# Projections a and b of the second layer: units of values mixed among the units of queries and keys

## The chip, the cores and the metric
One core of one Trainium2 chip runs the whole program. The metric is the device time of one execution in microseconds (us). The kernel before took 4078.23 us, the median of three runs (4077.02 to 4082.18). All data are float32. A measurement of this kernel can tell a difference of about 0.2% (8.2 us) from no change.

## The reference, cut to what matters
The program computes two transformer-like blocks one after the other. The first block has two layers, and each layer mixes tokens in three ways (a: differential attention, b: grouped attention, c: neighbourhood attention). The change touches only the projections ahead of a and b, and of these only those of the second layer:

```python
qa, ka, va, ga, qb, kb, vb, gb, qn, kn, vn, gn = split_proj(h @ w_in[l])
qa = axial_rope(rms_norm(qa.reshape(b, s, A_HEADS, 2, A_DK), diff_q_norm[l]), row, col)
ka = axial_rope(rms_norm(ka.reshape(b, s, A_HEADS, 2, A_DK), diff_k_norm[l]), row, col)
va_all = jnp.concatenate([va.reshape(...), va_c], axis=1)          # no norm, no rope
qb = axial_rope(rms_norm(qb.reshape(b, s, B_HEADS, HEAD_DIM), gqa_q_norm[l]), row, col)
kb = axial_rope(rms_norm(kb.reshape(b, s, B_KV_HEADS, HEAD_DIM), gqa_k_norm[l]), row, col)
ya = (rms_norm(oa, diff_subln[l]) * (1 - lam_init)) * jax.nn.silu(ga)
yb = map_query_blocks(lambda q_blk: gqa_attend(q_blk, kb_all, vb_all), qb) * jax.nn.silu(gb)
```

So queries and keys need a norm and a rotation after the matmul, values need only the matmul, and the gates (of b and c here) need a Silu. There are 1024 tokens and 256 context tokens: ten tiles of 128 tokens. In the second layer the two context tiles need keys and values, and no queries.

## The kernel before
The program is a row of stages, and each ends with a meeting of all engines (`nc.Block()`). Of the second layer these matter here, in this order: the output projection of the first layer (`stage_out_turned`), projection a (`stage_project_turned` at `project("a", ...)`), attention a (`stage_diff`), projection b (the same function at `project("b", ...)`), attention b (`stage_grouped`).

A projection stage works through a list of units. A unit "heads" takes one tile of 128 tokens, multiplies it on TensorE with the weights of queries and keys (eight matmuls over the depth of 1024, each told as two in the trace, into one PSUM bank), and sends it down a chain: ScalarE squares (L742), VectorE sums per head (L803) and adds epsilon (L804), ScalarE takes Ln and Exp (L219, L220), VectorE does one Newton step (L223 to L226) and scales the bank into `nrm` (L810, which sends `normed`), GpSimd multiplies by the gain and rotates (L863 to L872, or only L859 for the context tiles; it sends `rotated`), TensorE transposes (L660), ScalarE keeps the result (L729). I number the units of heads h0 to h9 (h8 and h9 are the context tiles, with keys alone). A unit "copy" (c0 to c9) multiplies a tile with the weights of the values, and ScalarE copies the bank into `V` (L750, which sends `parts_out`).

The order before is h0 to h9, then c0 to c9. After each unit's matmuls TensorE's program holds the transposes of the head unit whose position is at least two units back (`LAG = 2`), and it waits there for `rotated`. The next matmuls are behind that wait: each engine runs its list in order. The PSUM bank of a unit is `banks[n % len(banks)]` by its position n in the list, and unit n waits in `bank_read` until unit n - len(banks) has been read (for heads by `normed`, for copies by `parts_out`). Projection a has four banks, `(0, 1, 6, 7)`; projection b has the default of two, `(0, 1)`. In the second layer h0 and h1 of projection a are already computed at the end of the stage ahead of it (`ahead` of 2), so its own matmuls begin with the third unit.

Weights come through a ring of two slots. Chunk 0 of a stage (queries and keys) and chunk 1 (values) are both in it when the stage begins or soon behind. When the last unit of a chunk is done (`final`), TensorE sends `spent`, and SyncE's queue loads the chunk after the next into that slot. In projection a the chunk that follows chunk 0 is the first gate chunk, which `stage_diff` multiplies right behind its first scores (L951, then L990).

Projection b carries a second job, the norm of attention a's output (`sub`, four spans in the second layer): ScalarE squares (L715), TensorE sums (`mean_square`, L649), VectorE `sub_mean` (L779), ScalarE's two roots (`sub_root`), VectorE `sub_scale` (five passes, L787 to L792) in the turns of h4 to h7. ScalarE's `sub_root` waits for the `sub_scale` before. Projection b also takes the Silu of the three gate rows of attention b (L756) in the turns of the copies c2, c3 and c4. Silu and Ln/Exp are in different function tables, and a switch is an `ACT_TABLE_LOAD`.

Of the kernel before, what the change touches and what calls it, by code (L numbers as in the profile page):

```python
# [22 lines left out]
KC = D // P  # L23
SEQ, CTX = 1024, 256
XT, CT = SEQ // P, CTX // P
NT = XT + CT
# [540 lines left out]
    return src, flat.rearrange("p (h d) -> p h d", d=src.shape[2])  # L567


def stage_project_turned(pr, hT, YT, plan, work, ada=None, gate=None, raw=None, silu=(), sub=None, spare=None, banks=(0, 1), ahead=0):  # L570

    nc, S, ps = pr.nc, pr.S, pr.ps
    i0 = pr.next_use
    flat = ps[:].rearrange("p b n -> p (b n)")
    units = [("heads", spec, t) for spec in plan["heads"] for t in spec["tiles"]]
    headed = [(n, spec, t) for n, (kind, spec, t) in enumerate(units)]
    nh_units = len(headed)
    units += [("copy", plan["copy"], t) for t in range(NT)]
    chunks = 1 + max(spec["chunk"] for kind, spec, what in units)
    first = {c: min(n for n, u in enumerate(units) if u[1]["chunk"] == c) for c in range(chunks)}  # L580
    final = {c: max(n for n, u in enumerate(units) if u[1]["chunk"] == c) for c in range(chunks)}
# [1 line left out]

    def bank_read(eng, n):

        if n < nh_units:
            eng.wait_ge(*S["normed"](n + 1))
        else:
            eng.wait_ge(*S["parts_out"](n - nh_units + 1))

    def span(spec, t):
        return spec["span"](t) if "span" in spec else (0, spec["n_heads"])
# [6 lines left out]
    cols = ps[:, 7, 0:4 * jobs].rearrange("p (b w) -> p b w", w=2)  # L599
    spreads = gate["n"] if gate else 0  # L600
    spans = sub["spans"] if sub else []
    with nc.Block() as block:
        @block.sync
        def _(sp):
# [18 lines left out]
        @block.tensor  # L623
        def _(pe):
            def modulation(a):
                pe.wait_ge(*S[f"ada_in_{a % 2}"](16 * (a // 2 + 1)))
                if a:
                    pe.wait_ge(*S["rows_kept"](a))
                modulation_rows(pe, ps[:, 6, 0:2 * P], ada["cs"], ada["w"][:, a % 2]).then_inc(*S["rows_done"].inc())

            def columns(a):
                pe.wait_ge(*S["rows_kept"](a + 1))
                for m in range(2):
                    mm = pe.matmul(cols[:, 2 * a + m, :], ada["row"][:, a % 2, m * P:(m + 1) * P], ada["rows"], start=True, stop=True)
                mm.then_inc(*S["cols_done"].inc())

            def spread_gate(i):
                pe.wait_ge(*S["diag_ready"](i + 1))
                if i >= 2:
                    pe.wait_ge(*S["gate_kept"](i - 1))  # L640
                pe.matmul(ps[:, 6 + i % 2, :], gate["one"], gate["diag"][:, i % 2].rearrange("p b n -> p (b n)"), start=True, stop=True)\
                  .then_inc(*S["gate_spread"].inc())

            def mean_square(i):
                c, lo, hi = spans[i]
                pe.wait_ge(*S["group_squares"](i + 1))
                if i >= 2:
                    pe.wait_ge(*S["group_v"](i - 1))
                pe.matmul(ps[:, 3 + 2 * (i % 2), 0:hi - lo], sub["halves"], sub["sq"][:, 0:hi - lo], start=True, stop=True)\  # L649
                  .then_inc(*S["sub_mean"].inc())  # L650

            def transposes(m):
                n, spec, t = headed[m]
                pe.wait_ge(*S["rotated"](m + 1))
                if m >= 2:
                    pe.wait_ge(*S["qkT_kept"](m - 1))
                b0, b1 = turned_blocks(spec, t)
                for b in range(b0, b1):
                    at = (b - b0) * P
                    mm = pe.transpose(ps[:, 2 + 2 * (m % 2) + at // BANK, at % BANK:at % BANK + P], rot[:, m % 2, b * P:(b + 1) * P],  # L660
                                      work["ident"])
                mm.then_inc(*S["qkT_ready"].inc())

            done = 0
            for n, (kind, spec, t) in enumerate(units):
                c = spec["chunk"]
                if n == first[c]:
                    pr.arrived(pe, i0 + c)
                w = pr.view(i0 + c)
                if n >= len(banks):  # L670
                    bank_read(pe, n - len(banks))
                for k in range(KC if n >= ahead else 0):
                    if kind == "heads":
                        lo, hi = (h * spec["dim"] for h in span(spec, t))
                    else:
                        lo, hi = spec["lo"], spec["hi"]
                    mm = pe.matmul(ps[:, banks[n % len(banks)], 0:hi - lo], hT[:, k, t * P:(t + 1) * P], w[:, k, lo:hi],  # L677
                                   start=(k == 0), stop=(k == KC - 1))
                if n < ahead:
                    pe.sem_inc(*S["proj_done"].inc())  # L680
                else:
                    mm.then_inc(*S["proj_done"].inc())
                if n == final[c]:

                    pe.wait_ge(*S["proj_done"](n + 1))
                    pe.sem_inc(pr.spent, 1)
                while done < nh_units and headed[done][0] <= n - LAG:
                    transposes(done)
                    done += 1
                if 1 <= n < 1 + len(spans):  # L690
                    mean_square(n - 1)
                if 2 <= n < 2 + jobs:
                    modulation(n - 2)
                if 3 <= n < 3 + jobs:
                    columns(n - 3)
                if nh_units <= n < nh_units + spreads:
                    spread_gate(n - nh_units)
            while done < nh_units:
                transposes(done)
                done += 1  # L700

        @block.scalar
        def _(act):
# [30 lines left out]
            for n, (kind, spec, t) in enumerate(units):  # L734
                act.wait_ge(*S["proj_done"](n + 1))
                if kind == "heads":
                    m = n
                    h0, h1 = span(spec, t)
                    nh, w = h1 - h0, (h1 - h0) * spec["dim"]
                    if m >= 2:  # L740
                        act.wait_ge(*S["v_ready"](m - 1))
                    act.activation(sq[:, m % 2, 0:w], ps[:, banks[n % len(banks)], 0:w], ACT.Square).then_inc(*S["squares"].inc())  # L742
                    act.wait_ge(*S["v_ready"](m + 1))
                    pr.rsqrt_act(act, step, st[:, m % 2, 1, 0:nh], st[:, m % 2, 0, 0:nh]).then_inc(*S["e_ready"].inc())
                    if m < len(spans):
                        sub_square(m)
                    if 3 <= m < 3 + len(spans):
                        sub_root(m - 3)
                else:
                    act.activation(spec["dst"][:, t, :], ps[:, banks[n % len(banks)], 0:spec["hi"] - spec["lo"]], ACT.Copy)\  # L750
                       .then_inc(*S["parts_out"].inc())
                    if 2 <= t < 2 + len(silu):
                        if raw:
                            act.wait_ge(*S["gates_in"](16))
                        y = silu[t - 2]
                        act.activation(y, y, ACT.Silu)  # L756
                while kept < nh_units and headed[kept][0] <= n - LAG:
                    keep(kept)
                    kept += 1
# [2196 lines left out]
def layer(pr, l, io, T, const, x_src, ctx_src, dst, nx, loads, lead=None):  # L2956

    nc, S = pr.nc, pr.S
    hT, YT, small, mod = (T[k] for k in ("hT", "YT", "small", "mod"))
    last = l == LAYERS - 1  # L2960
# [27 lines left out]
    def small_work(w, name):  # L2988
# [7 lines left out]
                   "gain": [(gains[:, 0, 0:DIFF_D], 0, 8), (gains[:, 1, 0:DIFF_D], 8, 16)], "places": twice_place,  # L2996
                   "rope": rope_a, "tiles": every}],
        "copy": {"chunk": 1, "lo": 0, "hi": 256, "dst": V}}, 2 * BANK, True, banks=lambda sb: (0, 1, 6, 7),
        ahead=lambda sb: 2 if last else 0)
    with s, ExitStack() as w:  # L3000
        sb = lambda nm, shape: w.enter_context(nc.sbuf_tensor(f"{nm}_a_{l}", shape, F32))
        later = YT[:, 2:KC, :].rearrange("p k n -> p (k n)")
# [2 lines left out]
        with ExitStack() as v:  # L3005
            three = v.enter_context(nc.sbuf_tensor(f"PT_a_{l}", [P, 3, NT, P], F32))
            PT = [three[:, 0], three[:, 1], three[:, 2], later[:, 5 * NT * P:6 * NT * P].rearrange("p (b n) -> p b n", b=NT)]
            work = {"st": v.enter_context(nc.sbuf_tensor(f"stat_a_{l}", [P, 4, 8], F32)),
                    "rb": v.enter_context(nc.sbuf_tensor(f"rb_a_{l}", [P, 2, P], F32)),
                    "ro": v.enter_context(nc.sbuf_tensor(f"ro_a_{l}", [P, 2, 2 * P], F32))}  # L3010
# [16 lines left out]
    width = pieces[-1][1]  # L3027

    def norm_of_a(sb):
# [9 lines left out]
                   "gain": [(gains[:, 2, :], 0, BH), (gains[:, 3, :], BH, 8)], "places": plain_place(HD),  # L3039
                   "rope": rope_b, "tiles": every}],  # L3040
        "copy": {"chunk": 1, "lo": 0, "hi": 128, "dst": V}}, BANK, True,
        raw=lambda sb: (YT[:, 2:KC, 0:width], io["spill"][:, 2:KC, 0:width]), sub=norm_of_a,
        silu=lambda sb: [YT[:, k, 0:pieces[-1][1]] for k in range(2, 5)], **({} if last else {"ada": modulate}))
    with s, ExitStack() as w:
        sb = lambda nm, shape: w.enter_context(nc.sbuf_tensor(f"{nm}_b_{l}", shape, F32))
# [6 lines left out]
    gate = outer.enter_context(nc.sbuf_tensor(f"gate_{l}", [P, 2, D], F32))  # L3052
# [216 lines left out]
```

## Time and profile before

| what | us |
|---|---|
| median of 3 runs | 4078.23 |
| lowest, highest run | 4077.02, 4082.18 |
| the profiled execution's own time | 4075.55 |
| its span | 4073.8 |
| TensorE busy in the span | 3827.2 (94%) |
| projection a of the second layer | 1278.73 to 1383.63 (104.90) |
| projection b of the second layer | 1647.89 to 1748.99 (101.10) |

Times inside the span count from its start. The stage times run from a stage's first matmul to the first matmul of the next stage. TensorE's busy time is that of matmuls, whose ends are modelled; the next unit starts up to 0.17 us before the shown end of the one before, so lengths of units are best read from start to start. The profiled execution's own time is 2.68 us below the median.

### The profile page before, as it was taken

To read this page: it belongs to the slowest core of one execution; us is meant where nothing else is said; L and a number is where in the kernel's file an instruction comes from. 1 tells how busy PE (TensorE), PEld (TensorE's weight loads), DVE (VectorE), ACT (ScalarE), POOL (GpSimd) and SP (SyncE) were. 2 spreads that over 40 slices of the span, in tenths; PEclk is the share of its full clock that TensorE was granted. 3 is DMA by queue.
4 is the path that set the end of the run, shared out by engine and by line. 5 is a ranking of instruction groups with operands and counts; after the bars stand their busy time and mean duration, and the time that the engine had idled before them with its cause. 6 is when DMAs were issued, how large, how long until landed. Compare 5 with 4: busy or idle time off the path is not lost. (4 is left out here: it accounts for less than half of the span.)

```text
span 4073.8 us, 50392 instructions
## 1 busy us (share of the span) xinstructions
PE 3827.2 (94%) x19168; PEld 2358.4 (58%) x19168; DVE 2013.0 (49%) x4126; ACT 1284.9 (32%) x2389; POOL 701.4 (17%) x868
## 2 busy tenths in 40 slices
PE   5999998999999999899999999999878999999998
PEld 3655556765744655477566446656455487448843
DVE  3377455632634477456334312554355444664466
ACT  3244325522612344255234213442622211001100
POOL 2400240011003200500200000214032000430043
PEclk9999999999999999899999999999998999999999
DMA  4101240001021110100011301000000322452244
GB/s 178 44 19 37 95 156 19 2 16 69 6 73 60 47 40 18 64 17 2 16 69 53 93 11 42 21 1 21 21 21 32 104 83 84 172 187 93 83 165 155
DMA packets 108942, 253.69 MB, mean 62 GB/s; under 512 B 5201, under 2 KB 33873, under 8 KB 108321
## 3 DMA queue, kind: packets, MB, share of 16 engines
q1 hardware_dynamic: 102624, 230.28, 16.2%
q10 hardware_dynamic: 4816, 14.16, 0.9%
q0 software_dynamic: 1264, 6.04, 0.4%
q8 instruction: 155, 2.54, 0.3%
q14 instruction: 83, 0.67, 0.1%
HBM read 223.20 MB, written 27.26 MB: 61 GB/s over the span
## 5 line engine op out<-in xcount | busy, mean ns | idle before, releaser
L677 PE MATMUL ps<-ring,hT 128*128 128x384 f32 (+3 forms) x2176 | 675.8, 468 | 14.1 <-PEq L268 6.1
L677 PEld LDWEIGHTS ps<-ring,hT 128*128 128x128 f32 x2176 | 388.9, 195 | 261.6 <-issue 136.9
L1092 DVE TENSOR_REDUCE stat_a<-ps 128x1 f32<-128x1280 f32 (+1 forms) x144 | 196.6, 1368 | 181.2 <-PE ps L951 181.1
L990 PE MATMUL ps<-hT,ring 128*128 128x512 f32 (+1 forms) x640 | 280.2, 551 | 0.0
L1607 PE MATMUL ps<-ring,YT 128*128 128x512 f32 x576 | 250.2, 592 | 1.3 <-PEq L1369 1.3
L1032 ACT ACTIVATE YT<-ps,stat_a 128x1280 f32<-128x1280 f32 (+1 forms) x144 | 177.6, 1233 | 199.7 <-DVE stat_a L1092 197.7
L2009 ACT ACTIVATE hid<-hid 128x1024 f32<-128x1024 f32 x32 | 33.8, 1057 | 548.9 <-DVE hid L2089 548.9
L2029 POOL TENSOR_TENSOR Wd<-ring 128x512 f32<-128x512 f32 x64 | 85.1, 1330 | 677.0 <-DMA ring<-in_w_down 608.8
L1987 PE MATMUL ps<-Wd,const 128*128 128x512 f32 x384 | 185.9, 593 | 0.1
L1607 PEld LDWEIGHTS ps<-ring,YT 128*128 128x128 f32 x576 | 108.1, 190 | 131.4 <-issue 131.4
L1966 PE MATMUL ps<-Hc,Wu 128*128 128x256 f32 x768 | 171.1, 379 | 2.1 <-DVE Wu L2058 2.1
L1966 PEld LDWEIGHTS ps<-Hc,Wu 128*128 128x128 f32 x768 | 145.8, 190 | 22.3 <-DVE Wu L2058 2.5
L441 PE MATMUL ps<-ring,hT 128*128 128x512 f32 (+1 forms) x416 | 150.7, 521 | 1.9 <-PEq L1569 1.6
L1191 PE MATMUL ps<-qk_b 64*128 64x512 f32 (+1 forms) x600 | 128.7, 562 | 20.8 <-ACT P_b L1266 18.8
L1987 PE MATMUL ps<-ring,hid 128*128 128x512 f32 x256 | 133.3, 602 | 11.0 <-PE ps L1987 4.3
L1221 PE MATMUL ps<-const,P_b 128*128 128x128 f32 x984 | 137.9, 279 | 1.2 <-DVE YT L1131 0.9
L961 PEld LDWEIGHTS ps<-const,YT 128*128 128x128 f32 x656 | 69.1, 142 | 120.7 <-issue 105.1
L1256 ACT ACTIVATE PT_b<-ps 128x512 f32<-128x512 f32 x150 | 84.7, 596 | 171.6 <-PE ps L1221 171.5
L1266 ACT ACTIVATE P_b<-ps,stat_b 128x1280 f32<-128x1280 f32 (+1 forms) x108 | 132.8, 1235 | 6.4 <-DVE stat_b L1306 6.4
L1966 PE MATMUL ps<-hT,ring 128*128 128x256 f32 x512 | 120.9, 391 | 12.3 <-DVE hT L2108 6.6
L990 PEld LDWEIGHTS ps<-hT,ring 128*128 128x128 f32 x640 | 106.3, 191 | 40.1 <-issue 37.7
L2200 PE MATMUL ps<-hT,ring 128*128 128x348 f32 (+1 forms) x384 | 129.4, 466 | 0.0
(455 smaller groups left out, 6855.5 us busy)
## 6 DMA issues: line engine op xcount, KB each, us to landing
ring<-in_w_down SPq DMA_DIRECT2D x32, 2048.0 KB, 7.9
ring<-in_w_up SPq DMA_DIRECT2D x16, 2048.0 KB, 8.4
ring<-in_w_in SPq DMA_DIRECT2D x14, 2048.0 KB, 8.0
adaw_b<-in_w_ada SPq DMA_DIRECT2D x16, 1024.0 KB, 5.2
ring<-in_w_out SPq DMA_DIRECT2D x6, 2048.0 KB, 8.0
ring<-in_w_in SPq DMA_DIRECT2D x6, 1536.0 KB, 7.0
gates<-const SPq DMA_DIRECT2D x32, 256.0 KB, 2.5
x<-res SPq DMA_DIRECT2D x16, 512.0 KB, 2.9
```

What stands on the lines that cost most here:

```text
L441: mm = pe.matmul(ps[:, n % 2, 0:width], hT[:, k, t * P:(t + 1) * P], w[:, k, :], start=(k == 0), stop=(k == KC - 1))
L677: mm = pe.matmul(ps[:, banks[n % len(banks)], 0:hi - lo], hT[:, k, t * P:(t + 1) * P], w[:, k, lo:hi], start=(k == 0), stop=(k == KC - 1))
L990: mm = pe.matmul(ps[:, GB, 0:hi - lo], pr.view(i0 + c)[:, k, b % 4 * P:(b % 4 + 1) * P], hT[:, k, lo:hi], start=(k == 0), stop=(k == KC - 1))
L1032: act.activation(dst, scored_at(i, m), ACT.Exp, bias=st[:, i % 4, m:m + 1], accum_out=st[:, i % 4, 2 + m:3 + m])\
L1092: dve.tensor_reduce(st[:, i % 4, m:m + 1], scored_at(i, m), AX, ALU.max, negate=True)\
L1191: return pe.matmul(flat[:, at:at + width], qk[r, u["qb"], u["qt"] * P:(u["qt"] + 1) * P], qk[r, u["kb"], key:key + width], start=True, sto ...
L1221: mm = pe.transpose(ps[:, bank, (i - lo) * P:(i - lo + 1) * P], Pb[:, p % 2, e, b * P:(b + 1) * P], ident)
L1266: act.activation(Pb[:, p % 2, e, 0:nk[p] * P], scored_at(p, e), ACT.Exp, bias=st[:, p % 4, e:e + 1], accum_out=st[:, p % 4, 2 + e:3 + e]). ...
L1607: mm = pe.matmul(ps[:, 2 * (m % 2) + h, :], YT[:, k, t * P:(t + 1) * P], w[:, k, :], start=(k == 0), stop=(k == KC - 1))
L1966: mm = pe.matmul(up_at(n, x), a[:, k, :], b[:, k, :], start=(k == 0), stop=(k == 3))
L1987: mm = pe.matmul(ps[:, down_bank(pair, x), :], a, b, start=(j == 0), stop=(j == PAIRS - 1))
L2200: mm = pe.matmul(ps[:, dense_bank(u), 0:hi - lo], w[:, k, (b % 4) * P:(b % 4 + 1) * P], hT[:, k, lo:hi], start=(k == 0), stop=(k == KC - 1))
```

## The change
`stage_project_turned` gets a parameter `mixed`. If it is set, the list of units is h0 h1 c0 h2 c1 h3 c2 h4 c3 h5 c4 h6 c5 h7 c6 h8 c7 h9 c8 c9. All that went by position in the list (which unit is the m-th head, which wait frees a bank, when the `sub` job's sums are issued) now goes by look-up tables. The Silus of the gates are moved to the last two copies: one behind c8, two behind c9. `mixed` is set for projections a and b of the second layer alone; without it the order is that of before.

```diff
+    heads = [("heads", spec, t) for spec in plan["heads"] for t in spec["tiles"]]
+    copies = [("copy", plan["copy"], t) for t in range(NT)]
+    nh_units = len(heads)
+    if mixed:
+        units = heads[0:2] + [u for pair in zip(copies, heads[2:]) for u in pair] + copies[nh_units - 2:]
+    else:
+        units = heads + copies
+    headed = [(n, spec, t) for n, (kind, spec, t) in enumerate(units) if kind == "heads"]
+    order = {n: m for m, (n, spec, t) in enumerate(headed)}
+    others = {n: m for m, n in enumerate(n for n in range(len(units)) if n not in order)}
...
     def bank_read(eng, n):
 
-        if n < nh_units:
-            eng.wait_ge(*S["normed"](n + 1))
+        if n in order:
+            eng.wait_ge(*S["normed"](order[n] + 1))
         else:
-            eng.wait_ge(*S["parts_out"](n - nh_units + 1))
+            eng.wait_ge(*S["parts_out"](others[n] + 1))
...
+    turns = {NT - 2: silu[0:1], NT - 1: silu[1:]} if mixed else {2 + i: [y] for i, y in enumerate(silu)}
...
-                if 1 <= n < 1 + len(spans):
-                    mean_square(n - 1)
+                if 1 <= order.get(n, 0) < 1 + len(spans):
+                    mean_square(order[n] - 1)
...
-                    m = n
+                    m = order[n]
...
-                    if 2 <= t < 2 + len(silu):
+                    for y in turns.get(t, ()):
                         if raw:
                             act.wait_ge(*S["gates_in"](16))
-                        y = silu[t - 2]
                         act.activation(y, y, ACT.Silu)
...
-        ahead=lambda sb: 2 if last else 0)
+        ahead=lambda sb: 2 if last else 0, mixed=lambda sb: last)
...
+        mixed=lambda sb: last, raw=lambda sb: (YT[:, 2:KC, 0:width], io["spill"][:, 2:KC, 0:width]), sub=norm_of_a,
```

## Rows read from the trace of the kernel before
**Rows 1.** Busy time of each engine, granted clock, DMA; the two stages.
```profile
1278.73:1383.63 104.90, 94.78 (x360) 64.12 (x361) 36.42 (x70) 23.23 (x51) 57.74 (x76) 0.97 0.06 21
1647.89:1748.99 101.10, 88.50 (x362) 54.30 (x363) 45.84 (x94) 31.51 (x71) 56.49 (x62) 0.95 0.16 58
```
**Rows 2.** Waits of TensorE in a, then b: us, times, longest.
```profile
PE ps L660 <- POOL rot_a L872: 9.2, 3, 4.8
...
PE ps L660 <- POOL rot_b L872: 9.1, 2, 5.4
```
**Rows 3.** Timeline of TensorE, projection a: start, length, instructions, [idle before].
```profile
1290.64 1.96 PE L660 MATMUL ps<-const,rot_a 128*128 128x128 f32 x8 [4.80 <-POOL rot_a L872]
...
1300.11 1.04 PE L660 MATMUL ps<-const,rot_a 128*128 128x128 f32 x8
1300.99 7.03 PE L677 MATMUL ps<-ring,hT 128*128 128x512 f32 x16
...
1344.51 1.26 PE L660 MATMUL ps<-const,rot_a 128*128 128x128 f32 x8 [3.40 <-POOL rot_a L872]
...
1350.58 0.60 PE L660 MATMUL ps<-const,rot_a 128*128 128x128 f32 x4
...
1354.91 27.79 PE L677 MATMUL ps<-ring,hT 128*128 128x256 f32 x128
```
**Rows 4.** Timeline of projection a: h0's square, begin and end of its rotation.
```profile
1279.69 0.60 ACT L742 ACTIVATE sq_a<-ps 128x512 f32<-128x512 f32 x1
...
1283.44 1.41 POOL L863 TENSOR_TENSOR nrm_a<-nrm_a,small 128x256 f32<-128x256 f32 x2 [164.82 <-DVE nrm_a L810]
...
1287.79 2.79 POOL L872 TENSOR_TENSOR rot_a<-nrm_a,tmp_a 128x256 f32<-128x256 f32 x4
```
**Rows 5.** Timeline of TensorE, projection b.
```profile
1661.70 1.02 PE L649 MATMUL ps<-sub_sq_b,const 128*128 128x512 f32 x2
1662.56 7.03 PE L677 MATMUL ps<-ring,hT 128*128 128x512 f32 x16
1669.42 0.60 PE L660 MATMUL ps<-const,rot_b 128*128 128x128 f32 x4
...
1677.59 0.60 PE L660 MATMUL ps<-const,rot_b 128*128 128x128 f32 x4
...
1727.74 1.11 PE L660 MATMUL ps<-const,rot_b 128*128 128x128 f32 x4 [3.67 <-POOL rot_b L872]
...
1731.59 0.27 PE L660 MATMUL ps<-const,rot_b 128*128 128x128 f32 x1
...
1733.59 14.46 PE L677 MATMUL ps<-ring,hT 128*128 128x128 f32 x128
```
**Rows 6.** Timeline of VectorE, projection b: banks of h1, h3 and h8 read.
```profile
1666.22 0.69 DVE L810 TENSOR_TENSOR nrm_b<-ps,st_b 128x512 f32<-128x512 f32 x1
...
1680.70 0.69 DVE L810 TENSOR_TENSOR nrm_b<-ps,st_b 128x512 f32<-128x512 f32 x1
...
1728.13 0.29 DVE L810 TENSOR_TENSOR nrm_b<-ps,st_b 128x128 f32<-128x128 f32 x1
```
**Rows 7.** Timeline of GpSimd, projection b: h0's rotation ends, h7's begins.
```profile
1664.75 1.42 POOL L872 TENSOR_TENSOR rot_b<-nrm_b,tmp_b 128x384 f32<-128x384 f32 x2
...
1720.31 2.23 POOL L863 TENSOR_TENSOR nrm_b<-nrm_b,small 128x384 f32<-128x384 f32 x2 [2.83 <-DVE nrm_b L810]
```
**Rows 8.** Timeline of ScalarE, projection b: squares of h3, h5, h6; table, Silu.
```profile
1677.79 0.60 ACT L742 ACTIVATE sq_b<-ps 128x512 f32<-128x512 f32 x1 [5.04 <-PE ps L677]
...
1696.19 0.59 ACT L742 ACTIVATE sq_b<-ps 128x512 f32<-128x512 f32 x1
...
1706.42 0.59 ACT L742 ACTIVATE sq_b<-ps 128x512 f32<-128x512 f32 x1
...
1735.88 1.28 ACT L756 ACT_TABLE_LOAD   x1
1737.17 1.06 ACT L756 ACTIVATE YT<-YT 128x1024 f32<-128x1024 f32 x1
```
**Rows 9.** Weight chunks of 2 MB on the page: us from issue to landing.
```profile
ring<-in_w_in SPq DMA_DIRECT2D x14, 2048.0 KB, 8.0
```

More of the change, by code:

```diff
@@ L567, in plain, with stage_project_turned @@
     return src, flat.rearrange("p (h d) -> p h d", d=src.shape[2])
-def stage_project_turned(pr, hT, YT, plan, work, ada=None, gate=None, raw=None, silu=(), sub=None, spare=None, banks=(0, 1), ahead=0):
+def stage_project_turned(pr, hT, YT, plan, work, ada=None, gate=None, raw=None, silu=(), sub=None, spare=None, banks=(0, 1), ahead=0, mixed=False):
     nc, S, ps = pr.nc, pr.S, pr.ps
@@ L574, in stage_project_turned @@
     flat = ps[:].rearrange("p b n -> p (b n)")
[L575 to L578, printed above, removed]
+    heads = [("heads", spec, t) for spec in plan["heads"] for t in spec["tiles"]]
[8 more added lines that the diff above has]
+    others = {n: m for m, n in enumerate(n for n in range(len(units)) if n not in order)}
     chunks = 1 + max(spec["chunk"] for kind, spec, what in units)
@@ L3041, in layer @@
         "copy": {"chunk": 1, "lo": 0, "hi": 128, "dst": V}}, BANK, True,
-        raw=lambda sb: (YT[:, 2:KC, 0:width], io["spill"][:, 2:KC, 0:width]), sub=norm_of_a,
+        mixed=lambda sb: last, raw=lambda sb: (YT[:, 2:KC, 0:width], io["spill"][:, 2:KC, 0:width]), sub=norm_of_a,
         silu=lambda sb: [YT[:, k, 0:pieces[-1][1]] for k in range(2, 5)], **({} if last else {"ada": modulate}))
```

## The prediction, made before the changed kernel was run
> **What bounds the kernel now.** I read three views in this order. First the busy time of both stages by themselves [rows 1]: TensorE works 94.78 of 104.90 us in projection a and 88.50 of 101.10 us in b, so it sets the length of both, and 10.1 and 12.6 us of idle time are the most that a better filling can return, beside what the clock loses (the mean granted clock is 0.97 and 0.95, that is at most 0.03 x 104.9 = 3.1 and 0.05 x 101.1 = 5.1 us of lost work in stretches at 1.2 instead of 2.4 GHz). Then TensorE's waits [rows 2]: 9.2 us in a and 9.1 us in b are spent at the transposes, for GpSimd's rotation. Then the timelines, to see where these waits lie. In a the largest, 4.80 us, is for the first head's rotation [rows 3]: h2 is done at 1290.64 - 4.80 = 1285.84, the rotation ends at 1287.79 + 2.79 = 1290.58 [rows 4]. The next large one, 3.40 us at 1344.51 [rows 3], lies at the end of the heads, where the context tiles' units are short. Each is followed by a slow stretch: the transposes at 1290.64 and the next at 1300.11 are 9.47 us apart, where transposes and unit take 0.88 + 6.86 = 7.74 (1300.11 to 1300.99 [rows 3]; 1662.56 to 1669.42 [rows 5]), so 1.73 us are lost; 1344.51 to 1350.58 is 6.07 us instead of 0.88 + 3.45, 1.74 us lost. The copies are the reserve that the change wants to use: 27.79 / 8 = 3.45 us each in a, 14.46 / 8 = 1.79 us each in b [rows 3, 5] (the modelled end taken off).
>
> The question is thus whether a copy placed between two heads falls into a wait, or only moves work from one place to another. Two things decide it: how long a head takes to come back to TensorE, and which PSUM bank the next head needs.
>
> **Projection a, step by step.** *The beginning.* Behind c0, the first unit now, stand the transposes of h0. The rotation of h0 still ends at 1290.58, because h0 and h1 are computed in the stage before. Before, 7.1 us of h2 lay in front of this wait; now only 3.45 us of c0 do. TensorE stands from 1282.18 to 1290.64, 8.46 us instead of 4.80: 3.66 us more. The slow stretch behind it stays; I take the same 1.73 us, so the transposes of h1 come at 1300.11 as before.
>
> *The middle.* From the end of a head to its transposes: 0.20 us to the square (1677.59 to 1677.79 [rows 5, 8]), 1283.44 - 1279.69 = 3.75 us to the rotation, 1290.58 - 1283.44 = 7.14 us of rotation [rows 4], 0.06 us to TensorE: 11.15 us. TensorE has in this time transposes 0.88, a copy 3.45, a head 6.86: 11.19 us. The wait just vanishes, and every pair of units takes 11.19 us. With four banks a head needs the bank of the head two before it, long read. h2 ends at 1300.11 and h7 at 1300.11 + 5 x 11.19 = 1356.1.
>
> *The end.* Behind h7 come transposes of h6 (0.88), c6 (3.45) and h8, a unit of 256 columns (3.45, as a copy): 1363.9. The transposes of h7 need 1356.1 + 11.15 = 1367.2. So a wait of 3.3 us stands here, about the length of the one that is removed. Behind it: 0.88, c7 3.45, h9 3.45, 0.44, c8 3.45, c9 3.45, 0.44, together 15.56 us, and 1.74 us for the slow stretch as behind the 3.40 us of before: 1384.5. The last copy now ends before the last transposes, and these must be kept by ScalarE at a width of 512 columns, where before a copy of 256 columns ended the stage: 0.2 us more. Before, the last copies' matmuls ended at 1354.91 + 27.79 - 0.17 = 1382.5. So a is 2.0 + 0.2 = 2.2 us longer. Bounds: 0.5 us if the wait at the end brings no slow stretch; if the chain ran at its length beside a busy GpSimd (in b 1666.91 - 1661.70 = 5.21 us from a head's end to its bank read, against 1681.39 - 1677.59 = 3.80 [rows 5, 6]), each of five heads would wait 1.4 us: 2.2 + 7.0 = 9.2. GpSimd ends a head 0.04 us before the next head's matmuls do, so the free value is the near one, and I take 2.2.
>
> Weights: A_V has been loading since the stage before and lies behind two units of 6.9 us, with 8.0 us to landing [rows 9]: no wait at c0. The first gate chunk is loaded after h9, at about 1376.9 instead of 1341; it lands at 1384.9, and the next stage needs it behind its scores, later than 1387. Hidden, with some 2 us to spare; a landing later than that costs its lateness.
>
> **Projection b, step by step.** Here the two banks matter. By position, h1 to h9 all get bank 1, and c0 to c9 bank 0. A head therefore waits until the head just before it has been read (L810). Before, it was the head two before.
>
> *h2* waits for h1's bank, read at 1666.22 + 0.69 = 1666.91 [rows 6]. c0 is done at 1662.56 + 1.79 = 1664.35, the transposes of h0 wait to 1664.75 + 1.42 = 1666.17 [rows 7] and take 0.44 (half of 0.88). h2 starts at 1667.0 instead of 1662.56.
>
> *h3 to h7.* A period is the head 6.86, then 3.80 us until its bank is read (rows 5, 6: 1677.59 to 1681.39, GpSimd idle, as it will be here), and 0.06 to TensorE: 10.72 us. Transposes 0.44, the sum of squares 0.86 (1661.70 to 1662.56 [rows 5]) and the copy 1.79 lie inside the 3.80. So TensorE idles 0.8 to 1.6 us in each. The other loop, of ScalarE and VectorE with the norm of a, took 1706.42 - 1696.19 = 10.23 us [rows 8], and a copy of 0.2 us on ScalarE joins it: it stays below 10.72. h7 starts at 1667.0 + 5 x 10.72 = 1720.6 and ends at 1727.5; its bank is read at 1731.3.
>
> *The end.* From h7's rotation begun (1720.31) it took to 1727.74 until its transposes and to 1728.42 until h8's bank was read [rows 5 to 7]: 7.43 and 8.11 us, by GpSimd and by the last norm of a on VectorE. The same now, from 1731.36: transposes at 1738.8, h8 read at 1739.5. h8 itself ran from 1731.3 to 1733.1, so 5.7 us of idle time lie there, as 5.4 us did before [rows 2]. Transposes and c7 take 1731.59 - 1727.74 = 3.85 us with their slow stretch [rows 5]: 1742.65. h9 1.79, transposes 0.11, c8 1.79: 1746.35. c9 has position 19 and needs position 17's bank, h9's: 1744.44 + 3.80, less 0.4 for each of its three wide passes in the short form (L810 falls from 0.69 to 0.29 [rows 6]), = 1747.1. c9 ends at 1748.95, 1.1 us after the last matmul of before (1733.59 + 14.46 - 0.17 = 1747.88).
>
> *The Silus.* The one behind c8 (table 1.28, Silu 1.06 [rows 8]) is over at about 1749.1, when c9's copy is due: hidden. The two behind c9 are not: 2.1 us, and the last keep, in ScalarE's list behind them, ends the stage. Before, all three and the table load lay beside copies. Together b is 1.1 + 2.1 = 3.2 us longer. Bounds: 2.0 if the slow stretch at the end is spared, 5 if it is twice as long. The next stage's table load is beside its first scores and maxima, before and after.
>
> The Trainium skill, in "ScalarE: Activation LUTs", "What ACT_TABLE_LOAD costs", gives a switch of tables as the load plus a drain of about 1380 ns. In this trace the Silu starts 0.01 us behind the end of the load [rows 8], so no such drain is seen; with it the Silu behind c8 would push the other two by 1.4 us, and as an estimate by that page the whole would be 6.8 us instead of 5.4.
>
> **Sum.** 2.2 + 3.2 = +5.4 us. On the profiled execution (4075.55) that is 4080.95; it stands 2.68 us below the median of its runs, so I add the 5.4 to the median: 4083.6 us. That is 0.13%, and this kernel's measurement tells about 0.2% (8.2 us) from nothing.
>
> **Rivals.**
> 1. *The clock falls in every gap of b.* Each pair leaves 1.6 us idle around a short copy. If one slow stretch of 1.7 us goes with each of the six periods, b is 10 us longer, 4094 us; two are enough to pass 8.2 us. For it: the granted clock of the stage is already 0.95 [rows 1], and the filling of each gap is short units. Against: before, slow stretches came behind waits of 3.4 us and more. 0.14.
> 2. *The chain is contended.* If GpSimd's rotation overlaps the roots of the next head in a after all, the wait at every transposes is 1.4 us: +7.0 on a, 4090.6. The margin is only 0.04 us per pair, but the contention that would come from missing it is as small. 0.06.
> 3. *The filling works* (the other side). If the head's return is not the limit, because the bank wait in b is met earlier than L810's end or the first wait in a is shorter, the waits of [rows 2], 18.3 us, and their slow stretches, some 7 us, go into the copies: up to 25 us less, half of it likely, 4066. The sign turns where a pair of units in b takes under 9.8 us (10.72 - 5.4 / 6). Against: the banks by position leave no such pair. 0.05.
> 4. *A small gain or nothing.* Waits at the ends are shorter by 1 to 2 us each, clock spared: 4078 to 4080. 0.09.
>
> **How the numbers follow.** Forecast 0.66, with its own range of 4080 to 4087; rivals 0.14, 0.06, 0.05, 0.09. Predicted time 4083.6. The range takes in rival 4 and most of rivals 1 and 2: 4077.5 to 4091.5. Faster by over 0.2%: rival 3, 0.04. Slower by over 0.2%: rivals 1 and 2, and the upper part of the forecast (0.07): 0.27. Within: 0.69.
>
> **What would show it.** In a: a wait of 8.5 us at the first transposes, none at the transposes of h2 to h6, one of 3.4 us late. In b: matmuls of 512 columns released by L810 at every head from h2, 10.7 us apart; one wait of 5 to 6 us at the transposes of h7; two Silus as ScalarE's last work but one. Stage lengths of 107.1 and 104.3 us. The prediction is wrong if heads of b start less than 10 us apart, if the first wait of a is not longer than before, or if clocks fall between the heads of b.

## The result, and the profile after
The changed kernel took 4083.83 us (median of 12 runs, 4081.42 to 4093.63), the kernel before, beside it, 4076.85 us (12 runs, 4071.57 to 4082.18). The ratio is 1.0021, 95% interval 1.0014 to 1.0029: slower by 8.6 us (5.7 to 11.8), or by 7.0 us from median to median. The forecast was 4083.6 us and +5.4 us. The absolute time agrees to 0.2 us by luck: the kernel before ran 1.4 us faster over twelve runs than over the three shown ahead, and that offset hid most of the error in the difference. The difference, which the forecast was about, came out too small.

The profiled execution took 4083.69 us, 8.14 us more than that of before. The windows of the two stages, first matmul to first matmul of the next stage (columns as in [rows 1]):
```profile
1276.45:1382.65 106.20, 93.36 (x360) 62.95 (x361) 23.36 (x70) 23.01 (x51) 57.65 (x76) 0.97 0.06 21
1647.82:1755.17 107.35, 91.40 (x362) 54.14 (x363) 45.08 (x94) 31.95 (x71) 56.42 (x62) 0.95 0.16 56
```
Against [rows 1], a is 1.30 us longer and b 6.25 us: 7.55 of the 8.14 us. The remaining 0.6 us is the sum of three stretches with no change in them: 2.3 us less ahead of a (1276.45 against 1278.73), 0.9 more between the stages, 1.9 more behind b. They are within the spread of the kernel before (4071.57 to 4082.18).

TensorE in projection a (start, length, [idle before]). The line numbers have moved: L684 is the units' matmul, L667 the transposes, L816 the scaling, L762 the Silu.
```profile
1276.45 3.69 PE L684 MATMUL ps<-ring,hT 128*128 128x256 f32 x16 [0.60 <-PEq L1575]
1288.31 1.97 PE L667 MATMUL ps<-const,rot_a 128*128 128x128 f32 x8 [8.16 <-POOL rot_a L878]
...
1297.88 1.04 PE L667 MATMUL ps<-const,rot_a 128*128 128x128 f32 x8
...
1309.08 1.04 PE L667 MATMUL ps<-const,rot_a 128*128 128x128 f32 x8
...
1364.94 1.09 PE L667 MATMUL ps<-const,rot_a 128*128 128x128 f32 x8 [3.13 <-POOL rot_a L878]
1365.87 7.07 PE L684 MATMUL ps<-ring,hT 128*128 128x256 f32 x32
...
1381.08 0.63 PE L667 MATMUL ps<-const,rot_a 128*128 128x128 f32 x4 [0.30 <-PE ps L684]
```
The first line is c0 (256 columns), which now stands alone ahead of the first transposes: the wait is 8.16 us, where [rows 3] had 4.80. A slow stretch follows it, as before: the next transposes come 9.57 us later (9.47 before). From 1297.88 a pair of units takes 11.20 us and nothing waits, five times. Then comes a wait of 3.13 us at h7's transposes. The 7.07 us behind it are two units at full clock: here no slow stretch follows, unlike behind the 3.40 us of [rows 3].

TensorE in projection b:
```profile
1666.12 0.66 PE L667 MATMUL ps<-const,rot_b 128*128 128x128 f32 x4 [1.69 <-POOL rot_b L878]
1666.87 8.83 PE L684 MATMUL ps<-ring,hT 128*128 128x512 f32 x16
...
1679.40 7.13 PE L684 MATMUL ps<-ring,hT 128*128 128x512 f32 x16 [0.61 <-DVE nrm_b L816]
1686.37 0.60 PE L667 MATMUL ps<-const,rot_b 128*128 128x128 f32 x4
...
1690.22 7.13 PE L684 MATMUL ps<-ring,hT 128*128 128x512 f32 x16 [0.61 <-DVE nrm_b L816]
...
1741.00 1.11 PE L667 MATMUL ps<-const,rot_b 128*128 128x128 f32 x4 [5.40 <-POOL rot_b L878]
1741.91 5.66 PE L684 MATMUL ps<-ring,hT 128*128 128x128 f32 x32
...
1752.47 0.30 PE L667 MATMUL ps<-const,rot_b 128*128 128x128 f32 x1 [0.30 <-PE ps L684]
1755.17 3.69 PE L1197 MATMUL ps<-qk_b 64*128 64x512 f32 x12 [2.41 <-PEq L609]
```
From h3 on each head is released by the scaling of the head just before it; h2 comes behind h0's transposes. VectorE's line shows it, with the scaling of h3:
```profile
1689.48 0.69 DVE L816 TENSOR_TENSOR nrm_b<-ps,st_b 128x512 f32<-128x512 f32 x1
```
It ends at 1690.17 and h4 begins at 1690.22, 10.82 us after the head before. In this period TensorE works on 6.97 us of head, 0.43 of transposes, 0.86 of sums and 1.95 of copy, and waits 0.61. At the end ScalarE holds the stage:
```profile
1750.30 1.28 ACT L762 ACT_TABLE_LOAD   x1
1751.59 1.06 ACT L762 ACTIVATE YT<-YT 128x1024 f32<-128x1024 f32 x1
1752.55 0.26 ACT L757 ACTIVATE v_b<-ps 128x128 f32<-128x128 f32 x1
1752.71 1.99 ACT L762 ACTIVATE YT<-YT 128x1024 f32<-128x1024 f32 x2
1754.60 0.27 ACT L736 ACTIVATE qk_b<-ps 128x128 f32<-128x128 f32 x1
```
The two Silus behind c9 run after TensorE's last work, which began at 1752.47, and the next stage begins at 1755.17.

### The profile page after: what moved, and what is told of

It is laid out like the page before. It is cut to its first block and busy times, and to the rows that moved or that the text cites. A ratio compares the mean times of both kernels' runs of the same rounds, so it can differ in the third digit from the quotient of the medians.

```text
span 4081.9 us, 50391 instructions
## 1 busy us (share of the span) xinstructions
PE 3827.1 (94%) x19168; PEld 2355.9 (58%) x19168; DVE 1999.2 (49%) x4126; ACT 1285.2 (31%) x2389; POOL 700.7 (17%) x868
## 5 line engine op out<-in xcount | busy, mean ns | idle before, releaser
L684 PE MATMUL ps<-ring,hT 128*128 128x384 f32 (+3 forms) x2176 | 677.9, 468 | 16.4 <-PEq L268 6.1
L684 PEld LDWEIGHTS ps<-ring,hT 128*128 128x128 f32 x2176 | 388.7, 194 | 266.2 <-issue 138.8
L1972 PE MATMUL ps<-hT,ring 128*128 128x256 f32 x512 | 121.2, 391 | 12.4 <-DVE hT L2114 6.6
```

The lines of the kernel that those rows point to most:

```text
L1972: mm = pe.matmul(up_at(n, x), a[:, k, :], b[:, k, :], start=(k == 0), stop=(k == 3))
```

## The experiments
All comparisons are with runs of the kernel before on the same chip, from 5 to 12 runs of each kernel. Microseconds against before are worked out from the ratio. Stage lengths are from one profiled execution of each kernel. "The changed kernel" has 106.20 us in a and 107.35 us in b, the kernel before 104.90 and 101.10.

**One stage at a time.** The first leaves out `mixed` in projection b, the second in projection a.
```diff
-        mixed=lambda sb: last, raw=lambda sb: (YT[:, 2:KC, 0:width], io["spill"][:, 2:KC, 0:width]), sub=norm_of_a,
+        raw=lambda sb: (YT[:, 2:KC, 0:width], io["spill"][:, 2:KC, 0:width]), sub=norm_of_a,
```


> Mixed order in projection a alone, projection b as before. Theory (each stage lengthens by its own mechanism): stage a as in the changed kernel, 106.2 us from its first matmul to the next stage's (before 104.9), with a wait of about 8.2 us at the first transposes and one of about 3.1 us at those of h7; stage b at 101.1 us; whole +1 to +2 us against before. Rival (the loss is one of phases of the clock over the whole program, not of the two stages): the whole stands at the +7 to +9 us of the changed kernel although only one stage is changed.

```diff
-        ahead=lambda sb: 2 if last else 0, mixed=lambda sb: last)
+        ahead=lambda sb: 2 if last else 0)
```


> Mixed order in projection b alone (with the Silus behind c8 and c9), projection a as before. Theory: stage b 107 us (before 101.1), heads released by the scaling of the head just before, 10.83 us apart; whole +6 to +8 us against before, so nearly all of the loss. Rival (gap losses are shared evenly, or clock phases): +3 to +4 us.

Measured: a alone 1.0005 (0.9997 to 1.0014), +2.0 us, stages 106.20 and 101.63; b alone 1.0014 (1.0006 to 1.0022), +5.7 us, stages 104.86 and 105.91. Together 7.7 us, within the interval of the changed kernel's 8.6. The loss belongs to the two stages, and most of it to b. That a alone loses anything is not shown by the run times (the interval takes in 1); but the stage length of 106.20 us recurs, within 0.04 us, in the profiles of all six kernels here that have this order in a (the changed kernel and five of the runs).

The second kernel's projection b is 1.44 us shorter than that of the changed kernel, with the same order. This is its window:
```profile
1644.12:1750.03 105.91, 89.84 (x363) 53.68 (x363) 45.23 (x94) 31.96 (x71) 56.45 (x62) 0.97 0.16 56
```
And this is TensorE's timeline at h2, where the two differ:
```profile
1662.52 0.66 PE L667 MATMUL ps<-const,rot_b 128*128 128x128 f32 x4 [1.78 <-POOL rot_b L878]
1663.27 7.13 PE L684 MATMUL ps<-ring,hT 128*128 128x512 f32 x16
```
Behind a wait of 1.78 us h2 ran its 7.13 us; in the changed kernel it took 8.83 us behind a wait of 1.69 us. The granted clock tells them apart. Here are two windows of 2 us of the changed kernel, inside h2, and then two of the second kernel inside its h2:
```profile
1668.00:1670.00 2.00, 2.00 (x4) 0.75 (x3) 0.00 (x0) 0.00 (x0) 1.84 (x4) 0.50 0.00 0
1670.00:1672.00 2.00, 2.00 (x5) 0.87 (x4) 0.00 (x0) 0.00 (x0) 1.92 (x2) 0.79 0.00 0
```
```profile
1665.00:1667.00 2.00, 2.00 (x6) 0.95 (x5) 0.00 (x0) 0.00 (x0) 1.92 (x3) 1.00 0.00 0
1667.00:1669.00 2.00, 2.00 (x6) 0.81 (x5) 0.00 (x0) 0.00 (x0) 1.92 (x3) 1.00 0.00 0
```
The third number from the end is the clock: 0.50 is 1.2 GHz, 1.00 is 2.4. The same 16 matmuls took 1.7 us longer because the clock was at its lower level for part of them. Why it fell in one execution and not in the other stays open: the edit is in the other stage.

**Four banks in b.**
```diff
-        mixed=lambda sb: last, raw=lambda sb: (YT[:, 2:KC, 0:width], io["spill"][:, 2:KC, 0:width]), sub=norm_of_a,
+        mixed=lambda sb: last, banks=lambda sb: (0, 1, 6, 7) if last else (0, 1), raw=lambda sb: (YT[:, 2:KC, 0:width], io["spill"][:, 2:KC, 0:width]), sub=norm_of_a,
```


> The changed kernel with four PSUM banks (0, 1, 6, 7) by position in projection b of the second layer instead of two. Theory (the head waits for the bank of the head just before): TensorE no longer waits for the scaling at h3 to h8; the period falls from 10.83 to the 10.23 us of the loop of ScalarE and VectorE; c9 doesn't wait for h9; stage b 103.5 to 104.5 us instead of 107.3, whole 3 to 4 us under the changed kernel, still 2 to 4 us over before, because the copies then stand where TensorE was not waiting. Rival (the fill would work if only the banks allowed it): stage b under 98 us and whole 3 us or more under before.

Measured: 1.0009 (0.9999 to 1.0019), +3.7 us; stages 106.22 and 101.47. The waits of TensorE in b (us in total, times, longest):
```profile
PE ps L667 <- POOL rot_b L878: 11.4, 5, 6.1
PE ps L1197 <- PEq L609: 2.8, 1, 2.8
...
PE ps L667 <- PE ps L684: 0.6, 2, 0.3
```
No wait for `nrm_b` is left, so the wait for the head just before was by bank and goes with the bank. Stage b is 5.9 us shorter than in the changed kernel, where 3 to 4 were expected. Two slow stretches have a part in it: 1.7 us for h2, which ran at full clock here, and 0.9 us behind h7's wait, where the two units took 4.76 us instead of 5.66. That leaves 3.3 us for the banks. But b is then about where it was before the change (101.10), not under 98. TensorE's timeline shows why:
```profile
1673.04 0.60 PE L667 MATMUL ps<-const,rot_b 128*128 128x128 f32 x4
...
1682.99 0.60 PE L667 MATMUL ps<-const,rot_b 128*128 128x128 f32 x4
...
1735.44 1.11 PE L667 MATMUL ps<-const,rot_b 128*128 128x128 f32 x4 [6.15 <-POOL rot_b L878]
1736.35 4.76 PE L684 MATMUL ps<-ring,hT 128*128 128x128 f32 x32
```
The first pairs take 9.95 us, all of it TensorE's own work, so the copies fill no wait there; the waits for GpSimd's rotation come later and have grown to 11.4 us, from 9.1 [rows 2], and half of it is one wait at h7. So the rival falls: with four banks the loss of b is gone but for 0.4 us, and no gain appears.

**Copies only where the waits are.** The order is given as a string. The transposes of a head stand behind the unit of the head two later, as in the order of before; in the changed kernel two places back in the list was only one head back. Those of h0 in a stand behind c0. In b the heads have banks 0 and 1 in turn, and the copies four banks of their own.
```diff
-        units = heads[0:2] + [u for pair in zip(copies, heads[2:]) for u in pair] + copies[nh_units - 2:]
+        hs, cs = iter(heads), iter(copies)
+        units = [next(hs if x == "h" else cs) for x in mixed]
...
+    at = [n for n, spec, t in headed]
+    if mixed:
+        due = at[2:] + [at[-1] + 1, at[-1] + 2]
+        if mixed[3] == "c":
+            due[0] = 3
+    else:
+        due = [n + 2 for n in at]
+    slot = [banks[n % len(banks)] for n in range(len(units))]
+    if own:
+        slot = [order[n] % 2 if n in order else (6, 7, 3, 5)[others[n] % 4] for n in range(len(units))]
+    before = [max((q for q in range(n) if slot[q] == slot[n]), default=None) for n in range(len(units))]
...
-                if n >= len(banks):
-                    bank_read(pe, n - len(banks))
+                if before[n] is not None:
+                    bank_read(pe, before[n])
+                if own and others.get(n) == 2:
+                    pe.wait_ge(*S["group_v"](len(spans)))
...
-                while done < nh_units and headed[done][0] <= n - LAG:
+                while done < nh_units and due[done] <= n:
...
-        ahead=lambda sb: 2 if last else 0, mixed=lambda sb: last)
+        ahead=lambda sb: 2 if last else 0, mixed=lambda sb: "hhhchhhhhchch" + 7 * "c" if last else None)
...
-        mixed=lambda sb: last, raw=lambda sb: (YT[:, 2:KC, 0:width], io["spill"][:, 2:KC, 0:width]), sub=norm_of_a,
+        mixed=lambda sb: "hhhhhhhhcccchcccchcc" if last else None, own=lambda sb: last, raw=lambda sb: (YT[:, 2:KC, 0:width], io["spill"][:, 2:KC, 0:width]), sub=norm_of_a,
```


> Copies put only where the trace of before shows waits: a in the order hhhc hhhhh c h c h ccccccc, the first transposes behind c0; b in the order hhhhhhhh cccc h cccc h cc, heads on banks 0 and 1 in turn, copies on 6, 7, 3, 5 in turn. Theory (position decides): the first wait in a falls from 4.8 to about 1.4 us with no slow stretch behind it, those at its end vanish, stage a 93 to 95 us (before 104.9); in b the waits of 0.95, 5.41 and 1.64 us fill, stage b 88 to 91 us (before 101.1), limited at the end by the Silus behind c8 and c9; whole 18 to 25 us under before. Rival (the stages are bound by the heads' chain and no order of the copies helps): whole within 4 us of before.

Measured: 4051.83 us, ratio 0.9940 (0.9928 to 0.9952), 24.5 us faster than before. The windows of the two stages:
```profile
1279.56:1373.32 93.76, 91.17 (x360) 61.87 (x361) 35.72 (x70) 23.13 (x51) 57.69 (x76) 1.00 0.07 23
1638.14:1726.92 88.78, 84.42 (x363) 50.88 (x363) 46.65 (x94) 30.86 (x71) 56.52 (x62) 1.00 0.20 70
```
TensorE's largest wait in a, and then the three largest in b (L679 are the transposes here, L698 the units):
```profile
PE ps L679 <- POOL rot_a L892: 1.4, 1, 1.4
```
```profile
PE ps L1211 <- PEq L621: 2.9, 1, 2.9
PE ps L698 <- PEq L951: 1.4, 1, 1.4
PE ps L698 <- ACT v_b L771: 0.9, 1, 0.9
```
The first row of b is the wait ahead of the next stage, the second the one ahead of b's first matmul, and PEq is PE's own sequencer. So TensorE's waits for other engines inside the stages fall to 1.4 and 0.9 us, the clock is 1.00 in both, and both lengths lie in the expected ranges. By the lengths of the two stages the same ten copies are worth -23.5 us here and +7.6 us in the changed kernel. The order is not the only difference: the transposes stand a head later, and b has other banks. For the banks the kernel before this one gives a bound, since four of them with the alternating order left b at 101.47 us, 12.7 above this one; no run has this order in b on the two banks of before.

**Is it the alternation, or the first and last place?** This kernel has b as before, and a fully mixed, but from the third head on, with the transposes placed as in the kernel above (the edit is shown against that kernel).
```diff
-        ahead=lambda sb: 2 if last else 0, mixed=lambda sb: "hhhchhhhhchch" + 7 * "c" if last else None)
+        ahead=lambda sb: 2 if last else 0, mixed=lambda sb: "hhh" + 7 * "ch" + "ccc" if last else None)
...
-        mixed=lambda sb: "hhhhhhhhcccchcccchcc" if last else None, own=lambda sb: last, raw=lambda sb: (YT[:, 2:KC, 0:width], io["spill"][:, 2:KC, 0:width]), sub=norm_of_a,
+        raw=lambda sb: (YT[:, 2:KC, 0:width], io["spill"][:, 2:KC, 0:width]), sub=norm_of_a,
```


> Projection b as before; projection a fully mixed but from the third head on (h0 h1 h2 c0 h3 c1 ... h9 c6 c7 c8 c9), with the transposes of a head behind the unit of the head two later, and those of h0 behind c0. Theory (what costs in a is that only a copy stands before the first wait, and that the transposes of h7 come one head behind it; alternation itself costs nothing): the first wait 1.3 to 1.4 us without a slow stretch, no wait at h7's transposes, stage a 93 to 95 us as in the kernel with copies only at the waits, whole 10 to 13 us under before. Rival (a denser mix drains GpSimd, so the alternation itself costs): stage a 98 us or more.

Measured: 0.9973 (0.9962 to 0.9984), 11 us faster than before; stages 93.80 and 101.39. The window of a:
```profile
1282.53:1376.33 93.80, 91.18 (x360) 61.87 (x361) 27.23 (x70) 23.13 (x51) 57.69 (x76) 1.00 0.07 23
```
Its wait at h0's transposes:
```profile
1294.44 1.10 PE L679 MATMUL ps<-const,rot_a 128*128 128x128 f32 x8 [1.35 <-POOL rot_a L892]
```
In a the alternation is free: 93.80 against 93.76 us. What this kernel saves against the changed one is most of the 8.16 us of wait at h0's transposes, the slow stretch behind it, and the 3.13 us at h7's. This run changes the place of c0 and the distance of the transposes together, so it doesn't say by itself how the 12.4 us split between them; by the waits it is 6.8 us and a slow stretch of some 1.8 us for the first, 3.1 us for the second.

**The Silus.** The change moves them behind the last root. Three kernels take that apart. First, back to the turns of c2, c3 and c4:
```diff
-    turns = {NT - 2: silu[0:1], NT - 1: silu[1:]} if mixed else {2 + i: [y] for i, y in enumerate(silu)}
+    turns = {2 + i: [y] for i, y in enumerate(silu)}
```


> The changed kernel with the three Silus of projection b back in the turns of c2, c3 and c4, which in the mixed order stand between the roots of the heads. Theory (ScalarE's list has only 0.2 us to spare between sub_root and the next head's square, and each Silu there costs two table loads and a pass, 3.6 us): stage b about 4 to 6 us longer than the changed kernel's 107.35 us (some 3.4 us each behind the roots of h4 and h5, less behind h3, 2 us back at the end). Rival (ScalarE is a third busy, so it hides them; then the place of the Silus was worth nothing and their tail is a loss): stage b 105 us, 2 us shorter.

Measured: 1.0060 (1.0048 to 1.0073), +24.4 us against before; stage b 126.94 us, 19.6 more than the changed kernel. Both the theory (4 to 6 us more) and the rival (2 us less) were far off. ScalarE's groups in the stage:
```profile
L219 ACT ACT_TABLE_LOAD x9 | 11.5, 1283 | 19.7 <-DVE YT L798 19.6
L220 ACT ACT_TABLE_LOAD x9 | 11.5, 1283 | 0.2
...
L762 ACT ACT_TABLE_LOAD x3 | 3.8, 1283 | 0.1
```
I had counted two loads per Silu, six in all; there are 21. After the first Silu every Ln (L219) and every Exp (L220) of the stage loads a table of its own, because the joint set is asked for only once, at the head of the stage. So a run was added that asks for it again behind each Silu:
```diff
                         act.activation(y, y, ACT.Silu)
+                        if mixed:
+                            act.preload_act_table_set(LN_EXP)
```


> As the kernel with the Silus among the roots (stage b 126.94 us, 18 table loads at the roots' Ln and Exp), but with the joint Ln/Exp set asked for once behind each Silu. Theory (the 19.6 us lost there are loads: behind a Silu each Ln and each Exp asks for a set of its own): the 18 loads go, 3 in front of the Silus and 3 behind them stay; ScalarE's list is longer by 3.6 us behind the roots of h3, h4 and h5, of which it can hide all behind h3 and little behind h4 and h5; stage b 109 to 113 us. Rival (it is the place in ScalarE's list, not the loads): stage b stays over 120 us.

Measured: 1.0039 (1.0025 to 1.0053), +15.9 us against before; stage b 115.50 us. The 18 loads are gone; ScalarE's groups have three for the Silus and three for the joint set:
```profile
L762 ACT ACT_TABLE_LOAD x3 | 3.8, 1283 | 0.1
L764 ACT ACT_TABLE_LOAD x3 | 3.8, 1283 | 0.0
```
The second Silu and what stands around it, on ScalarE:
```profile
1708.51 1.28 ACT L762 ACT_TABLE_LOAD   x1
1709.81 1.06 ACT L762 ACTIVATE YT<-YT 128x1024 f32<-128x1024 f32 x1
1710.87 1.28 ACT L764 ACT_TABLE_LOAD   x1
1712.16 0.60 ACT L749 ACTIVATE sq_b<-ps 128x512 f32<-128x512 f32 x1
```
That took 11.4 of the 19.6 us away. The rest, 8.2 us, stays with the Silus at this place, each with a load on either side. The square of h6 follows that of h5 by 14.17 us (1697.99 to 1712.16, the second straight behind the load) instead of 10.83: 3.34 us, near the 3.6 us of two loads and a pass, and so does h7's. My 109 to 113 us missed a slow stretch in h7's matmuls, which took 10.02 us instead of 7.13:
```profile
1729.99 10.02 PE L684 MATMUL ps<-ring,hT 128*128 128x512 f32 x16 [3.37 <-DVE nrm_b L818]
```
That is 2.9 us. The tail of Silus at the end of the stage, 1.8 us (next run), is saved here.

Second, the Silus left out of b in the second layer. This kernel leaves a part of the computation out, since the gates enter raw, and it keeps the wait for their load:
```diff
+                    if raw and t == NT - 2:
+                        act.wait_ge(*S["gates_in"](16))
...
-        silu=lambda sb: [YT[:, k, 0:pieces[-1][1]] for k in range(2, 5)], **({} if last else {"ada": modulate}))
+        silu=lambda sb: [] if last else [YT[:, k, 0:pieces[-1][1]] for k in range(2, 5)], **({} if last else {"ada": modulate}))
```


> The changed kernel with the Silu of the gates of attention b in the second layer left out of the computation (the gates enter raw; only the wait for their load is kept). Theory (the two Silus behind c9 stand alone at the end of the stage): stage b 105.2 to 105.6 us instead of 107.35, by 1.8 to 2.1 us; everything up to c9's matmuls unchanged. Rival (the end of the stage is set by the last head's chain through GpSimd and the transposes, not by ScalarE): within 0.5 us of 107.35.

Measured: stage b 106.22 us, 1.13 less than the changed kernel and outside the 105.2 to 105.6 expected; the whole 1.0018 (1.0009 to 1.0027), not to be told from it. The time from the last transposes of the stage to the next stage falls from 1755.17 - 1752.47 = 2.70 us to 1766.10 - 1765.18 = 0.92 us: the tail of the two Silus is 1.78 us, at the lower end of the expected 1.8 to 2.1. The stage shows less of it because the wait at h0's transposes was 2.32 us in this run instead of 1.69.

Third, in the late mix, directly behind h9's roots:
```diff
-    turns = {NT - 2: silu[0:1], NT - 1: silu[1:]} if mixed else {2 + i: [y] for i, y in enumerate(silu)}
+    turns = {} if mixed else {2 + i: [y] for i, y in enumerate(silu)}
...
                     if 3 <= m < 3 + len(spans):
                         sub_root(m - 3)
+                    if mixed and silu and m == nh_units - 1:
+                        act.wait_ge(*S["gates_in"](16))
+                        for y in silu:
+                            act.activation(y, y, ACT.Silu)
```


> The late mix of e4 with the three Silus of projection b directly behind the roots of h9, ahead of the last two copies, instead of behind c8 and c9. Theory (ScalarE's list ends the stage: table load 1.28 and three passes, 4.3 us, beginning at once instead of behind c8): the next stage begins 0.6 to 0.9 us earlier, stage b 88.0 to 88.2 us instead of 88.78. Rival: the copies c8 and c9, now behind the Silus, hold TensorE by their banks or the keeps by their place, and nothing is won.

Measured: stage b 87.80 us instead of 88.78, 1.0 less and 0.2 better than expected; the last transposes of the stage now wait 1.6 us for ScalarE, so a part of the rival is seen too. In the run times it can't be seen: 0.9942 (0.9929 to 0.9955) against 0.9940.

## Why the prediction was right, point by point
**Right in mechanism, in both stages.** Every step that the forecast named is in the trace of after, but for one slow stretch in a: the longer first wait in a (8.46 us forecast, 8.16 measured), the pairs without a wait (11.19 and 11.20), the late wait at h7's transposes (3.3 and 3.13), the bank of the head just before in b (from h3 and not from h2 on; 10.72 and 10.82 to 10.84 us apart; shown by the run with four banks), the wait of 5 to 6 us at h7's transposes in b (5.40), the two Silus at the end (2.1 and 1.78; shown by leaving them out). The first gate chunk and the value weights caused no wait, as worked out.

**The size was too small, and the terms are known.** The forecast was 2.2 + 3.2 = 5.4 us, the trace has 1.30 + 6.25 = 7.55. That the sum is as near as this is in part luck, since a was 0.9 us too high and b 3.05 too low.
- In a, the slow stretch behind the late wait (1.74 us) did not come. The wait was 3.13 us, and nothing followed. The 0.2 us for ScalarE's last keep did not come either: the next stage begins 1.1 us behind TensorE's last work, as before.
- The forecast put a wait at nothing that both stages have twice. At the last unit of a chunk TensorE waits for its own last matmul before it sends `spent`, and transposes stand behind it. Before, this fell into a longer wait for GpSimd or behind the last matmuls. The trace shows 0.30 us of idle time, and with the modelled end the transposes come 0.47 us late (1365.87 to 1373.24 is 7.37 us for two units of 3.45). That is 0.9 us in a. In b the first costs 0.5 us, and the second falls in with a shorter wait for c9's bank.
- In b, no slow stretch was counted behind the short wait at h0's transposes, and one came, 1.7 us. The run with b alone, with the same order, didn't have it and is at 105.91, +4.8 us. The slow stretch behind the wait at h7 was counted at 1.6 us and cost 2.4: from the start of the transposes to c7 it was 0.91 us instead of 0.44, and c7 and h9 took 5.66 us instead of 3.74.
- In b, each of the six periods was 0.1 us longer, since a head takes 6.97 us and not 6.86 when it begins after a wait: 0.7 us over the stage. The tail at the end, in turn, was 0.5 us shorter than forecast.
- The measured 8.6 us stands at the mark of 0.2% (8.2 us) that I had set between no difference and slower, at the upper end of the likeliest case's own range (4080 to 4087, which is +1.8 to +8.8). The rest of the difference between 7.55 us and the ratio's 8.6 lies within its interval and outside the two stages; what it is made of stays open.

**The rivals.** The clock falling in every gap of b: no, the gaps of 0.6 to 0.9 us between the heads from h3 on are followed by units of 7.13 us, at full clock. But one slow stretch came ahead of them, in h2, so the last of the prediction's signs of being wrong, a clock that falls between the heads of b, was met once. The reason given against this rival, that slow stretches came behind waits of 3.4 us and more, was incomplete too. The trace of before has one in projection b behind a wait of 1.64 us, 2.75 us after a longer one:
```profile
1717.54 1.12 PE L660 MATMUL ps<-const,rot_b 128*128 128x128 f32 x4 [5.41 <-POOL rot_b L872]
1720.29 3.78 PE L677 MATMUL ps<-ring,hT 128*128 128x128 f32 x16 [1.64 <-DVE nrm_b L810]
```
At full clock such a unit takes 2.05 us behind a wait. The prediction says that its range takes in most of this rival; it doesn't, since the rival's 4094 us lies above 4091.5. The contended chain in a: no, the pairs keep 11.20 us. The filling works: not in this order. The prediction's reason against it, that the banks leave no such pair, was incomplete: four banks removed the bank waits and still gave no gain. What leaves no gain is that the copies stand where TensorE was not waiting, while the waits at h0's transposes and at the end stay.

**The table drain.** The Trainium skill, in "ScalarE: Activation LUTs", "What ACT_TABLE_LOAD costs", adds a drain of about 1380 ns to a load. The Silu behind c8 starts at 1751.59, 0.01 us behind the end of its table load (1750.30 + 1.28), and the load starts 0.02 us behind the copy before it. So this drain is not seen, and the measurement decides: with 1.78 us for the tail of the two Silus, the sum without the drain is the nearer one. In the kernel with 18 further loads, 17 of the Ln and Exp likewise start 0.01 to 0.02 us behind their load; the last but one Ln waited for VectorE.

## What to carry to other kernels
Filler work pays only where the timeline shows the engine waiting. Mark the waits with their times first, and put each filler directly ahead of the wait that it is to fill, without moving longer work away from there: the ten copies were worth -23.5 us in that way and +7.6 us when mixed in from the third place on. After reordering a list that shares PSUM banks by position, write down for each unit which unit it now waits for: alternating two kinds over two banks makes each kind wait for its own predecessor. A distance counted in places of the list, as for the transposes, shrinks in the same way. And keep functions of another table behind the last of a group; if they must stand inside, ask for the joint set again.

## What the runs showed of the hardware that I had not expected
- The slow stretch of TensorE's clock doesn't follow from the length of a wait alone. Behind 1.69, 1.70, 1.93 and 2.32 us at the same place of b the same unit took 8.83 us; behind 1.78 us it took 7.13, and behind 1.82 us 7.03 (four banks). Behind 3.40 us in a 1.74 us were lost, behind 3.13 us none. A stretch cost 1.7 us at h2 and up to 2.9 us elsewhere (10.02 us instead of 7.13, behind 3.37 us), so a difference of 2 to 3 us between two profiles need not be an effect of an edit.
- A Silu among Ln and Exp costs far more than its own switch where the joint set is asked for once: 18 loads of 1.283 us followed three Silus, and 11.4 us went with one line that asks again.
